# LayerNorm's inverse deviation: exp(-0.5 ln(v + eps)) on ScalarE in place of square root and VectorE reciprocal

## The edit

In `ln_finish` the square root of variance plus epsilon (ScalarE) and the reciprocal of it (VectorE) become the logarithm of variance plus epsilon and the exponential of -0.5 times that, both on ScalarE. The assumed durations handed to the scheduler change with it: 0.7 us for the exponential, under the same table name as the logarithm, where the reciprocal had 3.4 us.

```diff
-            S.op("act", lambda e: e.activation(out=q_, in_=q_, func=AF.Sqrt, bias=EPS, scale=1.0),
+            S.op("act", lambda e: e.activation(out=q_, in_=q_, func=AF.Ln, bias=EPS, scale=1.0),
                  reads=qk, writes=qk, dur=0.7, table="sqrt")
-            S.op("dve", lambda e: e.reciprocal(out=q_, in_=q_), reads=qk, writes=qk, dur=3.4)
+            S.op("act", lambda e: e.activation(out=q_, in_=q_, func=AF.Exp, scale=-0.5),
+                 reads=qk, writes=qk, dur=0.7, table="sqrt")
```

## The computation

```python
def layer_norm(x, g, b):
    mu = jnp.mean(xf, axis=-1, keepdims=True)
    xc = xf - mu
    var = jnp.mean(xc * xc, axis=-1, keepdims=True)
    y = xc * lax.rsqrt(var + LN_EPS) * g + b
...
for i in range(DEPTH):                      # DEPTH = 4
    j = i // N_MIXERS
    if i % N_MIXERS == 0:
        mix = conformer_conv(x, ...)        # GLU, causal depthwise conv, layer_norm, silu, projection
    else:
        mix = multiscale_pool(x, ...)
    x = layer_norm(alpha * x + mix, ln1_g[i], ln1_b[i])
    x = layer_norm(alpha * x + swiglu(x, ...), ln2_g[i], ln2_b[i])
```

## The kernel as it stood

| what | value |
|---|---|
| median of 3 runs | 2504.61 us (2503.14 to 2520.57) |
| the profiled execution's own time | 2510.31 us |
| span of its slowest core (core 5) | 2507.8 us |
| spans of the eight cores | 2478.4 to 2507.8 us |
| granted TensorE clock of the cores | 0.982 to 0.987 |
| busy: TensorE, VectorE, ScalarE, GpSimd | 96%, 66%, 44%, 9% |
| chain that ended last, by engine | PE 88%, issue 3%, DMA 3%, DVE 3%, ACT 1% |

### One profiled run, no edit

One profiled execution on the slowest core, in us unless ns is written; L12 is line 12 of the kernel. 1 busy time (PEld: TensorE's weight loads), 2 busy tenths in 40 slices (PEclk: granted clock), 3 DMA queues, 4 the chain that ended last, 5 costly groups with the idle time before them and its releaser, 6 DMA issues.

```text
span 2507.8 us, 32014 instructions; the slowest of 8 cores (2478.4 to 2507.8 us)
## 1 busy us (share of the span) xinstructions
PE 2397.4 (96%) x12320; PEld 1067.7 (43%) x12320; DVE 1666.7 (66%) x2357; ACT 1091.8 (44%) x1606; POOL 223.0 (9%) x404
## 2 busy tenths in 40 slices
PE   4897899999999999999999999999999999999994
PEld 1342344444444444444444444444444444444441
DVE  3369678548875886644775826875887588665237
ACT  4345545415362535264364554453536253524013
POOL 0000000010100010000100000001010000000013
PEclk9998899999999999999999999999999999999997
DMA  8896566544444354458664477755354534446554
GB/s 207 146 166 112 92 103 100 92 75 71 80 77 79 66 93 69 80 98 150 106 103 72 82 125 126 127 90 79 67 83 66 82 63 77 68 79 133 83 85 107
DMA packets 110374, 241.68 MB, mean 96 GB/s; under 512 B 11792, under 2 KB 52752, under 8 KB 110224
## 3 DMA queue, kind: packets, MB, share of 16 engines
q0 software_dynamic: 55296, 179.07, 43.9%
q1 hardware_dynamic: 54928, 60.58, 11.9%
HBM read 401.87 MB, written 16.78 MB: 167 GB/s over the span
## 4 chain that ended last, share of the span: by engine, by line
PE 88%; issue 3%; DMA 3%; DVE 3%; SPq 1%; ACT 1%; POOL 0%; ACTq 0%; DVEq 0%; POOLq 0%
PE ps L813 88%; SPq L717 1%; DMA ud<-sb_ust 1%; DMA sb_R<-x 1%; DVE sb_lnQ L405 1%; DMA sb_wM<-win 1%; DMA sb_x<-ud 0%; DVE sb_lnQ L426 0%; DVE sb_R L429 0%; DVE sb_R L431 0%; ACT sb_xT L440 0%; ACT sb_hT L617 0%; ACT sb_R L445 0%; DVE sb_ust L572 0%; SPq L595 0%
## 5 line engine op out<-in xcount | busy, mean ns | idle before, releaser
L813 PE MATMUL ps<-sb_xT,sb_wF 128*128 128x512 bf16 x5632 | 1235.8, 380 | 9.1 <-ACT sb_xT L440 9.1
L813 PEld LDWEIGHTS ps<-sb_xT,sb_wF 128*128 128x128 bf16 x5632 | 549.5, 98 | 690.8 <-issue 30.3
L813 PE MATMUL ps<-sb_hT,sb_wF 128*128 128x512 bf16 x2816 | 618.3, 379 | 0.0
L527 DVE TENSOR_TENSOR sb_hT<-ps,sb_sgF 128x512 bf16<-128x512 f32 x352 | 241.2, 685 | 367.9 <-PE ps L813 364.2
L524 ACT ACTIVATE sb_sgF<-ps 128x512 f32<-128x512 f32 x352 | 210.2, 597 | 540.0 <-PE ps L813 517.0
L813 PEld LDWEIGHTS ps<-sb_hT,sb_wF 128*128 128x128 bf16 x2816 | 274.4, 98 | 337.5 <-issue 9.9
L396 ACT ACTIVATE sb_lnX<-sb_R 128x512 f32<-128x512 f32 x224 | 139.6, 628 | 365.8 <-DVE sb_R L493 206.5
L493 DVE TENSOR_TENSOR sb_R<-sb_R,ps 128x512 f32<-128x512 f32 x256 | 175.4, 686 | 161.7 <-PE ps L813 161.4
L813 PE MATMUL ps<-sb_xT,sb_wM 128*128 128x512 bf16 x1024 | 235.2, 388 | 40.0 <-ACT sb_xT L726 26.6
L445 ACT ACTIVATE sb_R<-sb_R,sb_cst 128x512 f32<-128x512 f32 x256 | 193.8, 804 | 31.6 <-DVE sb_R L431 31.3
L405 DVE TENSOR_TENSOR sb_lnQ<-sb_lnQ,sb_lnX 128x512 f32<-128x512 f32 x266 | 195.5, 735 | 5.9 <-ACT sb_lnX L396 3.6
(11 more groups left out here) (76 smaller groups left out, 1299.6 us busy)
## 6 DMA issues: line engine op xcount, KB each, us to landing
sb_wF<-wgu POOLq DMA_DIRECT2D x176, 512.0 KB, 5.8
sb_wF<-wd POOLq DMA_DIRECT2D x136, 352.0 KB, 4.5
sb_x<-ud SPq DMA_DIRECT2D x192, 135.0 KB, 6.9
sb_wM<-win POOLq DMA_DIRECT2D x32, 512.0 KB, 8.4
sb_wM<-wout POOLq DMA_DIRECT2D x32, 512.0 KB, 6.3
sb_R<-x SPq DMA_DIRECT2D x16, 512.0 KB, 18.6
ud<-sb_ust SPq DMA_DIRECT2D x64, 128.0 KB, 7.2
y<-sb_R SPq DMA_DIRECT2D x16, 512.0 KB, 3.5
```

Source lines behind the costliest of these rows:

```text
L527: S.op("dve", lambda e, bu=bu, i=i, jj=jj, h=h: e.tensor_tensor(out=hT[:, jj, h * NT:(h + 1) * NT], in0=ps[:, bu, :], in1=sgF[:, i, :], op ...
L813: r = self.e.matmul(*a, **k)
```

## On the chip

Faster: a run takes 0.54% less time than it did.

With the change the kernel took 2494.26 us (median), 0.9946 of the time before, with a 95% interval of 0.9927 to 0.9965. That is 9 to 18 us less; 13.5 us at the middle of the interval. The ratio is that of the mean times of the executions in which no group of four cores ran at a lowered clock, so it is not the quotient of two medians. The profiled execution took 2489.74 us, with a span of 2488.2 us on its slowest core.

What follows compares the result with a forecast made beforehand. The prediction took TensorE to set the time where the change acts, idle only at the ends of the span. It summed 2504.6 - 3.3 - 2 = 2499.3, or 2500 us with a little given back, range 2488 to 2514.

Steps and rivals of the forecast that it cites:

- the middle gives nothing: Long middle, where TensorE is always busy: nearly all of the 134 us taken off VectorE becomes idle time there.
- 3.3 us in the last LayerNorm: Last LayerNorm: without the reciprocal, the queued subtractions go on at once, the exponential hides beside them; 3.3 us saved.
- Nothing from the LayerNorm before the last: LayerNorm before the last: about nothing saved, since VectorE sat 13.91 us in one addition while GpSimd worked through its multiplications.
- 2 us for the four LayerNorms of the first stage: Four LayerNorms before 300 us: up to 2.7 us each, but loads and casts stand beside them; 2 us in all.
- A little given back by the new order: Whole kernel: the new order gives back a little of the saving, so 2500 us rather than 2499.3.
- The slow side: Every LayerNorm: one more 1283 ns table load delays the FFN's Silu and TensorE; at most 51 us more, 2550 us.

## Review

### Why the prediction was in range, and its sum was not

The prediction took 2500 us, 5 us less than before, and the kernel took 2494.26; the range of 2488 to 2514 held it. The gain was more than twice the forecast one, so that the range held it is owed to its width of 26 us and not to the sum. The main cause of the outcome is the first mixer stage, before 300 us. Small differences are measured here on each core from one matmul near 190 us, the sums of the second LayerNorm inside the convolution mixer, to the end (medians of eight cores). With the change made in that stage alone, its new queue order included, this way fell from 2305.0 to 2293.6 us; with the change everywhere to 2291.9. The last LayerNorm gave 3.2 us more, and 1.2 us were lost just ahead of it.

- **That the middle gives nothing: right.** From 300 to 2400 us TensorE was busy 2100.00 of 2100.00 us before and after on one core, while VectorE's work fell from 1426 to 1315 us. With the new instructions in all but the four LayerNorms of the first stage and the old queue order, 3.4 us were gained, of which 2.9 at the end.
- **3.3 us in the last LayerNorm: right.** From its sums to the end it took 22.8 us before and 19.6 with the change. Six of the eight subtractions (two had run before the reciprocal, not none as the prediction read the rows) moved up to where it had been, and the exponential (0.63 us) ran beside them.
- **Nothing from the LayerNorm before the last: nearly.** From its sums to those of the last one took 33.2 us, still 33.2 with the new instructions in the old order, and 34.4 with the change. GpSimd held VectorE's addition to the end of its multiplications either way; the 1.2 us came with the new order.
- **2 us for the four LayerNorms of the first stage: the term that failed.** They were worth 11.4 us, more even than the 2.7 us for each that the prediction set as the most. Only 4.5 of these are the reciprocals themselves (new instructions there, old order), 2.5 above the 2 us taken. The other 6.9 are the new queue order, which the scheduler made once it was told 0.7 us on ScalarE in place of 3.4 on VectorE (the same four LayerNorms, order alone changed). In it VectorE's eight multiplications of the LayerNorm that the first FFN matmul waits for no longer stand behind all eight additions of the next token tile: they began 38.4 us after the sums, where it was 47.5 before and 42.8 with the new instructions in the old order (one core of each). The first FFN matmul, which came 52.8 us after the sums, came at 49.3 with the old order and at 44.5 with the new.
- **"A little given back by the new order": the wrong sign.** The order was treated as a nuisance and was, all stages together, 40% of the gain: 13.1 us with it, 7.9 without. Alone it is no gain at all: with the old square root and reciprocal in the new order the kernel became 0.65% slower (1.0039 to 1.0091), as TensorE waited 10.7 us on VectorE in the middle, where it waited 0.4 us with the change. So the two parts do not add: -7.9 us for the instructions, +14.9 for the order, -13.1 for both.
- **The slow side: not as described, and harmless.** The prediction's fear was that logarithm and exponential need different tables, one more load for each LayerNorm. In the old order no exponential had a load of its own, so logarithm and exponential share a table. In the new order a Silu was put between the two in some LayerNorms, and the loads rose from 78 to 115, 37 of 1283 ns, or 47 us on ScalarE. The time shows nothing of it: from the first FFN matmul to the sums of the LayerNorm before the last took 2193.3 us with the change in all 40 and 2193.3 with it in the first four only, where there are 79 loads.

The middle became 2.7 us shorter (2196.0 to 2193.3), and most of it is read from the 30 us behind the first FFN matmul. There TensorE waits once for VectorE to build the weights of the convolution (`sb_w`). First the kernel before, then the changed one, core 1 of each, the 30 us as window, length, busy PE, PEld, DVE, ACT, POOL, clock, DMA share and GB/s:

```profile
PE ps L813 <- DVE sb_w L584: 6.9, 1, 6.9
249.25:279.25 30.00, 23.14 (x151) 9.26 (x152) 23.16 (x31) 24.95 (x35) 0.00 (x0) 0.79 0.17 42
```

```profile
PE ps L814 <- DVE sb_w L585: 5.9, 1, 5.9
238.70:268.70 30.00, 23.81 (x159) 9.58 (x160) 23.49 (x36) 24.73 (x36) 0.00 (x0) 0.83 0.26 54
```

TensorE is idle 0.7 us less. The granted clock of these 30 us, a mixture of the levels 1.2 and 2.4 GHz, rose from 0.80 to 0.83 (medians of the cores), after TensorE had stood idle for 9.06 us just ahead of them in the kernel before and for 3.96 with the change; by estimate, 0.03 of 30 us are 0.9. With the change in the first stage alone the same two figures are found, 5.9 us and 0.83, and the same middle. What stays open is the last microsecond: in the kernel before, transfers held TensorE back by 0.9 to 3.2 us on four of the eight cores, with the change on none by more than 0.2, and one execution of each cannot tell whether that belongs to the change.

### What to carry to other kernels

Where a scheduler works from assumed durations, a new instruction with another duration or engine is a second change, of every queue. Time it by itself: issue the new instruction in the old order, and the old one in the new order. Here neither alone had the size of the whole, and one had not its sign.

Price a long instruction at the places where the engine that sets the time stands idle for it. In the old order 36 reciprocals were worth 3.4 us, nearly all of it in the last one, and the four of the first stage 4.5; with the order that they allow, the four were worth 11.4. For such sizes measure each core from a common event in the trace; the slowest core's time was too coarse for 2 to 5 us.

### What the runs showed of the hardware

Logarithm and exponential need one table load between them: in the kernel with both in the old order 39 loads stand before the 40 logarithms and none before an exponential. This agrees with the Trainium skill, "ScalarE: Activation LUTs", section "Table sets: the hidden batching unit", which lists one set that holds both. Its example counts about 2.7 us for a load. Here a load took 1283 ns in every row, and nothing came on top of it: near the end of the changed kernel a load began at 2437.27 us, right behind the activation before it, and the logarithm at 2438.57. That Silu is of another set is read from the loads alone: an exponential had a load of its own in just the 18 LayerNorms where a Silu ran between it and its logarithm. In one LayerNorm a Tanh ran between them; it had a load of its own, and the exponential behind it had none, so the set that was loaded for Tanh holds the exponential too.

A VectorE addition with both inputs in SBUF stood for 17.71 us while GpSimd worked through 14 elementwise instructions without a pause, and ended half a microsecond behind the last of them. Before the change a reciprocal, with its one input in SBUF, ran its usual 3.34 us in the same place beside GpSimd:

```profile
2458.68 3.34 DVE L426 RECIPROCAL sb_lnQ<-sb_lnQ 128x512 f32<-128x512 f32 x1
...
2459.29 7.38 POOL L429 TENSOR_TENSOR sb_R<-sb_R,sb_lnS 128x512 f32<-128x512 f32 x6
```

The Trainium skill, "SBUF — State Buffer", section "SBUF: two separate sides", tells of a port pair that VectorE with two SBUF inputs and GpSimd share, and that one of them holds for a whole instruction while the other is blocked. The reciprocal and the addition agree; that the addition did not get in between two of the 14 instructions is what the trace adds.
